# Seven-product feed-forward slabs in the first stage of layer 0, with stored weight sums, and prepared sums made beside down slabs

### What is the reference?

```python
def _swiglu(h, w1, w3, w2):
    return (jax.nn.silu(h @ w1) * (h @ w3)) @ w2
...
    for l in range(DEPTH):
        last = l == DEPTH - 1
        ml = _modulation(c, w_ada[l], b_ada[l])
        mc = _modulation(c_ctx[None], w_ada[l], b_ada[l])

        ffn1 = (ffn1_w1[l], ffn1_w3[l], ffn1_w2[l])
        lat = lat + 0.5 * ml[2] * _swiglu(_modulate(lat, norm_ffn1_g[l], ml[0], ml[1]), *ffn1)
        cx = cx + 0.5 * mc[2] * _swiglu(_modulate(cx, norm_ffn1_g[l], mc[0], mc[1]), *ffn1)
...
        h_cx = _modulate(cx, norm_mix_g[l], mc[3], mc[4])
...
            out_cx, s_f, s_b = _token_mixer(h_cx, *mix_w, zero_state, zero_state)
            cx = cx + mc[5] * out_cx
        out_lat, _, _ = _token_mixer(_modulate(lat, norm_mix_g[l], ml[3], ml[4]), *mix_w, s_f, s_b)
```

### What was edited?

Pairs 5 to 10 of (0,1,0) and of (0,0,0), 24 slabs, become halved. The weight sums are made in (0,1,0), stored, and loaded again in (0,0,0). Pair 3 of (0,1,1) becomes plain, so that 14 sums are prepared instead of 16: eight beside the down slabs of (0,1,0), six beside those of (0,0,0), none beside the gate and up slabs of (0,0,0).

```diff
--- before.py
+++ after.py
@@ -48,9 +48,11 @@
 ENDS = (slice(0, 4), slice(4, 6), slice(6, 8))
 
 
-HALVED = {(0, 0, 1): range(1, 11), (1, 0, 0): range(1, 11), (1, 0, 1): range(2, 11), (1, 1, 0): range(1, 11), (0, 1, 1): range(3, 11)}
+HALVED = {(0, 0, 1): range(1, 11), (1, 0, 0): range(1, 11), (1, 0, 1): range(2, 11), (1, 1, 0): range(1, 11), (0, 1, 1): range(4, 11),
+          (0, 1, 0): range(5, 11), (0, 0, 0): range(5, 11)}
 HALVED_Z = {(0, 1): range(14), (0, 0): range(14), (1, 0): (0, 1, 2, 3, 6, 7, 8, 9)}
 PREPARED = [(kind, 0, 1, 1, p) for p in HALVED[0, 1, 1] for kind in ("gate", "up")]
+PREPARED_RUNS = (8, len(PREPARED))
 HALVED_DOWN = [(1, 0, 0), (1, 0, 1)]
 
 
@@ -74,6 +76,8 @@
 
     if stage[0] in ("gate", "up") and stage[1:4] == (1, 1, 0) and is_halved(stage):
         return (stage[0], 1, 0, 0, stage[4])
+    if stage[0] in ("gate", "up") and stage[1:4] == (0, 0, 0) and is_halved(stage):
+        return (stage[0], 0, 1, 0, stage[4])
     if stage in PREPARED:
         return stage
     return None
@@ -270,13 +274,15 @@
 def with_prepared(plan):
 
     slabs = [n for n, stage in enumerate(plan) if is_slab(stage)]
-    start = slabs.index(plan.index(("gate", 0, 0, 0, 2)))
-    before = [[] for _ in plan]
-    for i in range(len(PREPARED)):
-        at = start + 1 + 9 * i // 5
-        before[slabs[at]].append(("prepare", i))
-        before[slabs[at + 2]].append(("keep", i))
-        before[slabs[at + 3]].append(("load", i))
+    before, done = [[] for _ in plan], 0
+    for s, end in zip((1, 0), PREPARED_RUNS):
+        start = slabs.index(plan.index(("down", 0, s, 0, 0, 0)))
+        for i in range(done, end):
+            at = start + 1 + 8 * (i - done) // 5
+            before[slabs[at]].append(("prepare", i))
+            before[slabs[at + 2]].append(("keep", i))
+            before[slabs[at + 3]].append(("load", i))
+        done = end
     return [one for more, stage in zip(before, plan) for one in (*more, stage)]
 
 
@@ -410,7 +416,7 @@
         self.combined_at, self.read_at, reads = {}, {}, [0, 0]
         self.kept, self.kept_at, saves = {}, {}, [0, 0]
         sources = {source_of(stage) for stage in plan if is_slab(stage) and source_of(stage)} - set(PREPARED)
-        self.prepared, self.last_before, self.follow = False, None, []
+        self.last_before, self.follow, prepared, following = {}, {}, 0, 0
         self.halved, self.halved_slab, self.last_halved, self.halves_at, self.sums_at = {}, [], {}, {}, {}
         self.summed_at, self.set_of, self.set_free, self.hid_halves = {}, {}, {}, {}
         set_freed, set_read, self.set_read = [0, 0], [0, 0], {}
@@ -425,11 +431,14 @@
                 self.group[n] = groups
                 self.freed[groups] = None
                 groups += 1
-            if kind == "prepare" and not self.prepared:
-                self.prepared, self.last_before = True, self.halved_slab[-1]
+            if kind == "prepare" and stage[1] in (0, *PREPARED_RUNS):
+                prepared, following = min(end for end in PREPARED_RUNS if end > stage[1]), 0
+                for i in range(2):
+                    self.last_before[stage[1] + i] = len(self.halved_slab) - 1
             if is_halved(stage):
-                if self.prepared and len(self.follow) < 2:
-                    self.follow.append(n)
+                if prepared and following < 2:
+                    self.follow[n] = prepared
+                    following += 1
                 if n in self.group:
                     assert groups < 4 or self.freed[groups - 4], (n, stage)
                     self.freed[groups] = None
@@ -1034,9 +1043,14 @@
                         sp.dma_start(ada_w[k % len(ada_w)], a["w_ada"][l * 4 * N_MOD + i]).then_inc(a_full[k % len(ada_w)], 16)
                     if stage[0] == "load":
                         i = stage[1]
-                        if i < 2:
-                            sp.wait_ge(fb_slab, at.last_before + 1)
-                        else:
+                        if i in at.last_before:
+                            last = at.last_before[i]
+                            sp.wait_ge(fb_slab, at.halved_slab[last] + 1)
+                            for nth in (last - 1, last):
+                                if nth in at.kept_at:
+                                    half, count = at.kept_at[nth]
+                                    sp.wait_ge(sums_kept[half], count)
+                        if i >= 2:
                             sp.wait_ge(prep_kept[i % 2], 16 * (i // 2))
                         what, l, s, j, p = PREPARED[i]
                         sp.dma_start(wsums[:, i % 2, :], a["w13"][(2 * l + j) * 22 + 2 * p + (what == "up")]).then_inc(prep_in[i % 2], 16)
@@ -2298,7 +2312,7 @@
                             dve.wait_ge(fb_slab, at.halved_slab[nth - 2] + 1)
                         if m in at.follow:
                             for i in range(2):
-                                dve.wait_ge(prep_kept[i], 16 * (len(PREPARED) // 2))
+                                dve.wait_ge(prep_kept[i], 16 * (at.follow[m] // 2))
                         dve.wait_ge(*loaded(k))
                         (b11, b12), (_, b22) = weights_of(stage[1:], ring[:, ring_place(k), :])
                         t1, _, t3, _ = mixed_of(stage[1:], nth)
```

### What did one profiled run look like?

How to read it: one execution, slowest core, us unless ns; L and a number is a source line. 1 busy time by engine, 2 the same in 40 slices (tenths; PEclk the granted TensorE clock), 3 DMA queues, 4 the chain that set the end, 5 groups by cost and what they waited for, 6 DMA issues and landing times.

```text
span 2939.7 us, 45502 instructions
## 1 busy us (share of the span) xinstructions
PE 2763.6 (94%) x19558; PEld 2424.9 (82%) x19558; DVE 1278.8 (44%) x2537; ACT 554.0 (19%) x882; POOL 725.8 (25%) x656
## 2 busy tenths in 40 slices
PE   8999999999999999999999999999999999856666
PEld 6888998889999899889999988889988888533342
DVE  3865545446564324745456643525357212111111
ACT  2101221114121101010034216210012221100000
POOL 0000355624121076057821120028810000000000
PEclk9999999999999999999999999999999999987888
DMA  9765467764574555798558644364434338999998
GB/s 405 295 259 195 166 237 279 275 226 168 198 308 143 203 200 208 277 342 299 205 190 321 243 137 157 130 233 167 166 135 144 121 133 352 383 430 430 431 429 371
DMA packets 87084, 734.19 MB, mean 250 GB/s; under 512 B 9888, under 2 KB 11040, under 8 KB 19296
## 3 DMA queue, kind: packets, MB, share of 16 engines
q1 hardware_dynamic: 78864, 686.08, 61.1%
q10 hardware_dynamic: 8016, 45.15, 3.7%
HBM read 692.00 MB, written 38.80 MB: 249 GB/s over the span
## 4 chain that ended last, share of the span: by engine, by line
PE 81%; DMA 16%; DVE 2%; issue 1%; ACT 0%; POOL 0%; SPq 0%; DVEq 0%; POOLq 0%; ACTq 0%
PE ps L1428 27%; PE ps L1457 16%; PE ps L1479 13%; DMA work<-in_w_moe 11%; PE ps L1654 7%; DMA kept_sums<-wsums 3%; PE ps L1490 3%; PE ps L1684 2%; PE ps L1233 2%; PE ps L1543 1%; PE ps L1255 1%; DVE work L2151 1%; PE ps L1467 1%; PE ps L1661 1%; DMA ring<-in_w 1%; PE ps L1360 1%
## 5 line engine op out<-in xcount | busy, mean ns | idle before, releaser
L2151 DVE TENSOR_TENSOR work<-work,ps 128x128 f32<-128x128 f32 (+3 forms) x796 | 253.8, 362 | 693.9 <-PE ps L1428 381.2
L2900 POOL TENSOR_TENSOR wsums<-ring,wsums 128x512 f32<-128x512 f32 (+1 forms) x236 | 321.7, 1363 | 488.6 <-DVE wsums L2151 479.4
L1428 PE MATMUL ps<-work,wsums 128*128 128x128 f32 x3584 | 425.6, 276 | 5.8 <-POOL wsums L2900 5.8
L1428 PEld LDWEIGHTS ps<-work,wsums 128*128 128x128 f32 x3584 | 413.1, 193 | 6.6 <-POOL wsums L2900 6.6
L1479 PE MATMUL ps<-work,ring 128*128 128x256 f32 x1760 | 385.5, 380 | 0.0
L1479 PEld LDWEIGHTS ps<-work,ring 128*128 128x128 f32 x1760 | 332.4, 190 | 46.2 <-issue 2.1
L2900 POOL TENSOR_TENSOR wsums<-ring 128x512 f32<-128x512 f32 (+1 forms) x164 | 204.6, 1268 | 398.2 <-DMA ring<-in_w 197.3
L2151 DVE TENSOR_TENSOR work<-work 128x128 f32<-128x128 f32 (+4 forms) x584 | 275.4, 520 | 48.1 <-ACT eb L1923 25.9
L1457 PE MATMUL ps<-h,ring 128*128 128x256 f32 x1088 | 242.8, 384 | 7.5 <-ACT h L1891 2.9
L1457 PE MATMUL ps<-ring 128*128 128x256 f32 x1088 | 238.5, 380 | 1.1 <-ACT ring L1891 1.1
L1457 PEld LDWEIGHTS ps<-h,ring 128*128 128x128 f32 x1088 | 206.6, 192 | 39.7 <-issue 6.8
(11 more groups left out here) (323 smaller groups left out, 3079.5 us busy)
## 6 DMA issues: line engine op xcount, KB each, us to landing
ring<-in_w SPq DMA_DIRECT2D x210, 1024.0 KB, 6.8
work<-in_w_moe SPq DMA_DIRECT2D x22, 4096.0 KB, 33.7
ring<-in_w_moe SPq DMA_DIRECT2D x22, 4096.0 KB, 33.2
ring<-in_w_in SPq DMA_DIRECT2D x80, 1024.0 KB, 4.8
work<-in_w_ada SPq DMA_DIRECT2D x40, 1024.0 KB, 5.4
kept_sums<-wsums ACTq DMA_DIRECT2D x36, 1024.0 KB, 8.3
wsums<-kept_sums SPq DMA_DIRECT2D x36, 1024.0 KB, 4.9
ring<-in_w_ada SPq DMA_DIRECT2D x32, 1024.0 KB, 6.4
```

The source lines that it names most:

```text
L1428: last = nc.tensor.matmul(ps[:, b, place * P:place * P + P], *((other, one) if tokens_first else (one, other)), start=(k == 0 and (first o ...
L2151: return nc.vector.tensor_tensor(o, i0, i1, op)
L2900: return nc.gpsimd.tensor_tensor(o, i0, i1, ALU.subtract)
```

### How long did it take before?

| what | before |
|---|---|
| median time, 3 runs | 2939.88 us (2935.8 to 2944.31) |
| the profiled execution, time / span | 2941.45 us / 2939.7 us |
| PE busy | 2763.6 us, 94% |
| DVE busy | 1278.8 us, 44% |
| POOL busy | 725.8 us, 25% |
| stores of weight sums | 36 of 1 MB, 8.3 us from issue to landing (median) |
| loads of stored sums | 36 of 1 MB, 4.9 us |

### Faster or slower?

The kernel now needs 0.81% more time.

The changed kernel takes 2961.61 us in the median (2959.72 to 2963.17, 4 runs), against 2937.84 us of the kernel before beside it: ratio 1.0081, 95% interval 1.0068 to 1.0095, so 24 us slower. The profiled execution took 2960.84 us, its span is 2958.8 us (2941.45 and 2939.7 us before).

What follows compares the result with a forecast made beforehand. TensorE was taken to bound the kernel where the change acts. The terms summed to 30 - 8 - 8 + 1 = 15 us slower, giving 2955 us, with a range of 2929 to 2974 us.

Steps and rivals of the forecast that it cites:

- halving is worth 0.7 us a slab where nothing waits: First feed-forward: a halved slab takes TensorE 6.25 us against 6.97 plain; the twelve of (0,0,0), only loading sums, give 8 us.
- the twelve slabs of (0,1,0) lose 22 us: Pairs 5 to 10 of (0,1,0): 30 us more from engines taking turns, about 8 us taken off by slack.
- the engines' turns: In (0,1,0), GpSimd and VectorE alternate: 9.5 us a slab instead of 6.97, twelve slabs cost 30 us more.
- 8 of slack: In (0,1,0), slack of some slabs ahead, from buffers and sums made two slabs early, takes off about 8 us.
- the charge of all of GpSimd's time, 5.2 us a slab, to VectorE: In (0,1,0), four subtractions of 1.31 us a slab, 5.2 us, add wholly to VectorE's 4.3 us of multiply-adds.
- The 4.3 us a slab: Beside (0,1,0), VectorE's multiply-adds from SBUF to SBUF: busy 12.34 us in 20, or 4.3 us a slab.
- transfers push the same way: In (0,1,0), each slab gets a store with DMA share already 0.72; slower too, no size of its own.
- preparing the sums of a later stage beside the down slabs shows little: Beside the down slabs, preparing sums should show little on TensorE; no size given.
- The plain pair of (0,1,1): The pair made plain again, two slabs, costs 1.4 us.
- The prediction's other outcome: In (0,1,0), multiply-adds leave GpSimd enough gaps, TensorE never waits: all 15 us gained, 2926 us; faster by over 0.3%: 0.22.

### Why was the prediction right?

**The main cause.** In the twelve slabs of pairs 5 to 10 of the context's first feed-forward, (0,1,0), GpSimd makes the weight sums while VectorE does multiply-adds from SBUF to SBUF for the modulation vectors. The two slow each other: a multiply-add takes 2173 ns in the median instead of 1280. VectorE, stretched by about 31 us of work and given the additions that seven products need, is busy 111 of 115 us and empties PSUM late; TensorE waits. With the subtractions cut to 16 columns the kernel takes 2930.4 us instead of 2961.6; with the same subtractions merely added to the kernel before, idle, it takes 2947.0 instead of 2936.9.

**Step: halving is worth 0.7 us a slab where nothing waits, 8 us over the twelve slabs of (0,0,0), the latent's first feed-forward.** It held: that stretch shortened by 7.8 us, and with the preparing moved but no slab halved it kept its length. Loads of stored sums cost nothing that TensorE shows.

**Step: the twelve slabs of (0,1,0) lose 22 us (30 for the engines' turns, less 8 of slack) against plain slabs.** They lost 25.3 us. The mechanism was right, but the size was close partly by luck, through errors that offset each other. Too large was the charge of all of GpSimd's time, 5.2 us a slab, to VectorE. VectorE's work was stretched by 31 / 12 = 2.6 us a slab. Where the two engines alternate, a subtraction delays a multiply-add by some 0.9 us and not by its whole 1.3, and beside VectorE's additions from PSUM it delays nothing. Too small was VectorE's own work. The 4.3 us a slab came from one window of 20 us; over the twelve slabs of the kernel before VectorE was busy 59.6 us, 5.0 a slab. Left out was what halving gives VectorE to do, additions of 1.47 us a slab and a sum of activations, and what TensorE loses on the clock. The 8 us taken off for slack no run measured by itself.

**What the loss is made of on TensorE.** With the subtractions cut, TensorE was busy 82.2 us with these slabs (with plain slabs, before, 89.2). The kernel after needs 114.5 us for the same matmuls. Its waits from 100 to 222 us (total, times, longest) are:

```profile
PE ps L1442 <- DVE work L2165: 7.9, 4, 3.2
PE ps L1399 <- ACT pmt L1833: 5.8, 1, 5.8
PE ps L1388 <- DVE work L2171: 2.9, 1, 2.9
PE ps L1442 <- POOL wsums L2914: 2.2, 2, 1.4
PE ps L1512 <- DVE h L2165: 2.0, 1, 2.0
PE ps L1442 <- DVE rs L2168: 1.5, 1, 1.5
```

The fifth falls before 105.9 us; the others make 20.3 us. All but the 2.2 us for sums name VectorE, or ScalarE (5.8 us), and this one goes back to VectorE too:

```profile
115.22 1.07 PE L1388 MATMUL ps<-work,ones 128*32 128x256 f32 x16 [2.90 <-DVE work L2171]
119.94 8.15 DVE L2165 TENSOR_TENSOR h<-x,rs 128x256 f32<-128x256 f32 x8 [0.48 <-ACT rs L1898]
130.97 0.58 ACT L1833 ACTIVATE pmt<-ps 128x512 f32<-128x512 f32 x1
```

ScalarE is to copy what TensorE had ready at 116.3 us, but in its order the eight pieces of h come first, each after a piece of VectorE's normalisation, and that took 8.15 us instead of 2.8. With a slab's own work behind them, it copies at 130.97 us.

The remaining 114.5 - 82.2 - 20.3 = 12 us are busy time: the same matmuls, slower after gaps. The granted clock was 0.72 and 0.74 in the worst windows, between its two levels of 1.2 and 2.4 GHz, and 1.00 with the subtractions cut. The slow matmuls stood behind waits of 1.3 to 5.8 us; behind one wait of 1.4 us none were slow. The prediction had no term for this. The Trainium skill names these two levels in "TensorE: Matmul & The Clock Gate", section "Part 1: The HAM clock gate"; the 16 matmuls that took 3.63 us after the gap, against 1.95 us, agree with a halved clock.

**Step: transfers push the same way.** Right in sign and small. With the stores and loads of these sums cut to 64 KB each the kernel took 2958.3 us, 3 us less. The loads were late at times, but after VectorE. In the timeline after, the queue that issues loads stands still until VectorE ends a slab of `w_ada`, the weights of the modulation vectors, and then issues that load and the next weight slab's in one go:

```profile
192.01 0.33 SPq L1043 DMA_DIRECT2D work<-in_w_ada  x1
192.02 1.47 DVE L2165 TENSOR_TENSOR work<-work,ps 128x128 f32<-128x128 f32 x5
192.38 1.24 SPq L1090 DMA_DIRECT2D ring<-in_w  x1
193.54 3.78 PE L1442 MATMUL ps<-ring 128*128 128x128 f32 x16 [3.25 <-DVE work L2165]
```

At 192.0 us VectorE is through with multiply-adds and begins the additions of a slab that TensorE had done by 171.7 us (each slab waits for the additions of the third before it); 1.5 us later TensorE starts, after 3.25 us idle. It is one chain: VectorE's lateness reaches the loads and PSUM alike.

**Step: preparing the sums of a later stage beside the down slabs shows little.** It held: 1.1 us in the kernel after. The moved preparing and the one plain pair alone gave 2935.97 us against 2936.88. The plain pair of (0,1,1) cost 1.3 us, as forecast (1.4).

**The sum.** Forecast 30 - 8 - 8 + 1 = 15 us; measured 0.9 + 25.3 + 1.1 - 7.8 + 1.3 - 1.7 = 19 us between the profiled spans and 24 us between the medians, as the profiled execution before lies 4 us above its median. The prediction's other outcome, 2926 us if TensorE never waited, is nearly what cutting the subtractions gave, 2930.4 us: the arithmetic of halving was sound, its place was not.

### What carries over to other kernels?

Before giving an idle engine new work, look at what its neighbour does in that stretch: GpSimd stood at 0% beside (0,1,0), but it was not free to use, because VectorE's operations with two SBUF inputs pay for it. Find the price in a stretch of the same trace where both already run together (here 477 ns against 1486), and add to it the work that the change gives the neighbour itself. Where the engine that then fills up also frees PSUM and load buffers, its lateness reaches TensorE at once, and TensorE's clock makes the gaps dearer than they look.

### What did the runs show of the hardware?

- Where multiply-adds of 128x1024 with two SBUF inputs and subtractions of 128x512 both never pause, the two engines alternate, one instruction each about every 2.2 us. With idle subtractions added, about 160 to 200 us, 20 subtractions took 42.0 us, and 17 multiply-adds and 2 TENSOR_SCALARs beside them 39.6. Undisturbed that is 25.2 and 23.3 us (at 1.26, 1.281 and 0.749 us each), 48.5 us of work within 42. The same section of the Trainium skill, "Who interferes with whom", says of VectorE's two-port modes that the later one "fully blocks" until the other is through; for these forms with two SBUF inputs the measurement decides: about a seventh overlaps. Which part of an instruction that is, no run here tests.
- TENSOR_SCALAR, with one SBUF tensor as input, is stretched as well: 749 ns before, 1696 ns beside the idle subtractions. The additions that read PSUM kept 342 ns, and RECIPROCAL, beside the idle subtractions, its 1.75 us.
- The twelve slabs took 114.5 us, of which 82.2 us would do without waits (TensorE's busy time with the subtractions cut to 16 columns). Of the 32 us between, 12 us, over a third, were matmuls that ran slower, at a granted clock of 0.88 in the mean of the stretch, after gaps of 1.3 to 5.8 us.
